# Retention values turned by plain transposes, their means taken by ScalarE and subtracted by VectorE

**Trace summary.** The page is one execution under the profiler, slowest core; times in us unless marked ns, Lnnn a source line. Parts: engine busy times, 40 slices in busy tenths (PEclk is TensorE's granted clock), DMA queues, the critical chain, the costliest instruction groups (busy, mean ns, idle before and its releaser), DMA issues.

```text
span 1312.6 us, 17811 instructions
## 1 busy us (share of the span) xinstructions
PE 1289.9 (98%) x6708; PEld 1096.7 (84%) x6708; DVE 947.3 (72%) x1475; ACT 590.4 (45%) x926; POOL 345.8 (26%) x254
## 2 busy tenths in 40 slices
PE   8999999999999999999999999999999999999997
PEld 7788888778887888888888888888888988888886
DVE  7776655876687668888678888786785577777663
ACT  3533222321264346666422586653352577734441
POOL 0000200055520014655434221122115322221122
PEclk9999999999999999999999999999999999999998
DMA  9846666546635710111343212223432112211111
GB/s 290 275 145 197 188 199 196 158 145 201 185 96 169 221 61 21 41 53 49 97 138 119 113 65 78 83 67 114 142 111 101 61 65 69 93 64 65 65 64 65
DMA packets 54725, 155.17 MB, mean 118 GB/s; under 512 B 7152, under 2 KB 30832, under 8 KB 44016
## 3 DMA queue, kind: packets, MB, share of 16 engines
q1 hardware_dynamic: 54640, 154.04, 37.8%
HBM read 151.92 MB, written 2.10 MB: 117 GB/s over the span
## 4 chain that ended last, share of the span: by engine, by line
PE 83%; DVE 7%; issue 4%; ACT 3%; SPq 2%; POOL 1%; DMA 1%; DVEq 0%; POOLq 0%; ACTq 0%
PE bank L1052 24%; PE bank L1054 23%; PE bank L1053 23%; PE bank L1428 2%; PE bank L1413 1%; PE bank L1432 1%; PE bank L1301 1%; DVE keep L2602 1%; PE bank L1604 1%; SPq L957 1%; ACT w_hi L1651 1%; PE bank L1631 1%; PE bank L1629 1%; PE bank L1401 1%; PE bank L1400 1%
## 5 line engine op out<-in xcount | busy, mean ns | idle before, releaser
L1052 PE MATMUL bank<-h_lo,w_hi 128*128 128x512 f32 (+1 forms) x1048 | 401.2, 383 | 2.6 <-DVE w_lo L1996 1.8
L1054 PE MATMUL bank<-h_hi,w_hi 128*128 128x512 f32 (+1 forms) x1048 | 396.3, 378 | 0.0
L1053 PE MATMUL bank<-h_hi,w_lo 128*128 128x512 f32 (+1 forms) x1048 | 396.0, 378 | 0.0
L1996 DVE TENSOR_TENSOR w_lo<-w_raw,w_hi 128x2048 fp32r<-128x2048 f32 (+2 forms) x88 | 200.3, 2276 | 76.7 <-ACT w_hi L1651 76.0
L1052 PEld LDWEIGHTS bank<-h_lo,w_hi 128*128 128x128 f32 x1048 | 197.2, 188 | 39.6 <-issue 2.5
L1054 PEld LDWEIGHTS bank<-h_hi,w_hi 128*128 128x128 f32 x1048 | 197.1, 188 | 37.1
L1053 PEld LDWEIGHTS bank<-h_hi,w_lo 128*128 128x128 f32 x1048 | 197.3, 188 | 35.9 <-issue 0.5
L1651 ACT ACTIVATE w_hi<-w_raw 128x2048 fp32r<-128x2048 f32 (+2 forms) x87 | 159.1, 1829 | 90.1 <-PE bank L1054 74.0
L2024 DVE SCALAR_TENSOR_TENSOR acc<-ada_raw,cond_four,acc 128x1024 f32<-128x1024 f32 x62 | 86.9, 1401 | 3.3
L1779 ACT ACTIVATE tmp<-bank 128x512 f32<-128x512 f32 x48 | 28.5, 596 | 79.6 <-PE bank L1054 78.3
L2602 DVE TENSOR_TENSOR_SCAN keep<-keep,rmats 128x127 f32<-128x127 f32 (+2 forms) x64 | 57.8, 942 | 1.0
(11 more groups left out here) (366 smaller groups left out, 2669.8 us busy)
## 6 DMA issues: line engine op xcount, KB each, us to landing
w_raw<-wt SPq DMA_DIRECT2D x78, 1024.0 KB, 5.4
ada_raw<-adat SPq DMA_DIRECT2D x256, 128.0 KB, 3.0
ada_first<-adat SPq DMA_DIRECT2D x8, 1024.0 KB, 7.9
ada_raw<-adat SPq DMA_DIRECT2D x32, 256.0 KB, 5.6
w_raw<-wt SPq DMA_DIRECT2D x8, 640.0 KB, 4.0
spare_raw<-wt SPq DMA_DIRECT2D x3, 1024.0 KB, 5.4
x<-xt SPq DMA_DIRECT2D x8, 256.0 KB, 7.9
w_raw<-wt SPq DMA_DIRECT2D x16, 128.0 KB, 4.0
```

What stands on the lines that cost most here:

```text
L1052: pe.matmul(dst, ah, bl, start=start, stop=False, skip_group_check=True)
L1053: pe.matmul(dst, al, bh, start=False, stop=False, skip_group_check=True)
L1054: return pe.matmul(dst, ah, bh, start=False, stop=stop, skip_group_check=True)
L1996: dve.tensor_tensor(w_lo[wb[T]][:, 0:n], w_raw[wb[T]][:, 0:n], f(w_hi[wb[T]][:, 0:n]), ALU.subtract).then_inc(w_lo_done, 1)
```

**Starting point.**

| what | value |
|---|---|
| median of 3 runs | 1313.23 us (1312.03 to 1318.74) |
| the profiled execution | 1314.54 us, span 1312.6 us |
| TensorE (PE) busy | 1289.9 us, 98% |
| VectorE (DVE) busy | 947.3 us, 72% |
| ScalarE (ACT) busy | 590.4 us, 45% |
| GpSimd (POOL) busy | 345.8 us, 26% |
| mean granted TensorE clock | 0.996 |
| chain that ended last | PE 83%, DVE 7%, issue 4%, ACT 3% |

**Reference program.**

```python
def retention(q, k, v):
    ...
    scores = jnp.einsum('bhncd,bhnmd->bhncm', qc, kc) * dmask[None, :, None]
    o_inner = jnp.einsum('bhncm,bhnme->bhnce', scores, vc)
    ...
    o = (o_inner + o_cross).reshape(b, h, s, v.shape[-1])
    mu = jnp.mean(o, axis=-1, keepdims=True)
    var = jnp.mean(jnp.square(o - mu), axis=-1, keepdims=True)
    return (o - mu) * lax.rsqrt(var + EPS)
```

**Modification.** For retention units the turn becomes the plain transpose that the other units have. ScalarE empties the bank in four activations of 128x128, each with a running sum into v_sum. VectorE then adds -1/128 of the sum to tmp, in place, rounds it to av_hi, and writes av_lo. GpSimd's cast goes. ScalarE waits, from the second such unit on, until VectorE has read the sums of the unit before.

```diff
--- before.py
+++ after.py
@@ -367,7 +367,7 @@
                 steps.append(dict(op="att_out", l=l, u=a, g=base + a))
             if u == 7:
                 steps.append(dict(op="mix_split", l=l, high=range(2), low=range(4)))
-            chunk("VT", None, l=l, u=u, g=base + u, tmp=u >= SP_PAIRS, cast=u >= SP_PAIRS)
+            chunk("VT", None, l=l, u=u, g=base + u, tmp=u >= SP_PAIRS)
             after_tile(T)
             if u == 7:
                 steps.append(dict(op="mix_split", l=l, high=range(2, 6), low=range(4, 6)))
@@ -472,6 +472,7 @@
         st_p = place("st_p", [P, NB], F32)
         st_rho = place("st_rho", [P, NB], F32)
         v_stats = place("v_stats", [P, 2, 6], F32)
+        v_sum = place("v_sum", [P, NB], F32)
         v_mv = place("v_mv", [P, 2, 2], F32)
         v_sd = place("v_sd", [P, 2], F32)
         v_rs = place("v_rs", [P, 2], F32)
@@ -595,7 +596,6 @@
 
         ident = mats[:, MAT["ident"]:MAT["ident"] + P]
         ones = mats[:, MAT["ones"]:MAT["ones"] + P]
-        center = mats[:, MAT["center"]:MAT["center"] + P]
         strict = mats[:, MAT["strict"]:MAT["strict"] + P]
 
         floors = rmats[:].rearrange("p a b -> p (a b)").bitcast(F32)
@@ -929,6 +929,7 @@
             if C in SPLIT_POST:
                 eng.wait_ge(post_done, SPLIT_POST[C])
 
+        SUMS_READ = {b["C"]: a["post"] for a, b in itertools.pairwise(d for d in kinds if d["kind"] == "VT")}
         POST_VT_BEFORE = {}
         before = None
         post_of = {}
@@ -1309,11 +1310,7 @@
                     pe.wait_ge(chunk_taken, taken(C - 1))
                     for b in range(NB):
                         o, v = dst[:, b * P:(b + 1) * P], v_raw[:, b * P:(b + 1) * P]
-                        if d["u"] < SP_PAIRS:
-                            ins = pe.transpose(o, v, ident)
-                        else:
-
-                            ins = pe.matmul(o, v, center, start=True, stop=True)
+                        ins = pe.transpose(o, v, ident)
                 else:
                     order = MIX_ORDER if kind in ("OUT2", "OUT3") else range(DC)
                     for i, k in enumerate(order):
@@ -1767,6 +1764,14 @@
                     dst = qkv[:, d["n"], :]
                 elif kind == "SZ":
                     func, dst = ACT.Silu, sz[:, d["n"], :]
+                elif kind == "VT":
+                    if d["g"] > SP_PAIRS:
+                        act.wait_ge(post_done, SUMS_READ[C])
+                    for b in range(NB):
+                        w = slice(b * P, (b + 1) * P)
+                        ins = act.activation(dst[:, w], src[:, w], ACT.Identity, accum_out=v_sum[:, b:b + 1])
+                    ins.then_inc(chunk_taken, 1)
+                    return
                 elif kind == "AV":
                     if d["g"] >= 1:
                         act.wait_ge(post_done, POST_VT_BEFORE[d["C"]])
@@ -2153,9 +2158,12 @@
                     lo, hi = (ak_lo, ak_hi) if kind == "AK" else (aq_lo, aq_hi)
                     ins = dve.tensor_tensor(lo, rot_y[:], f(hi), ALU.subtract)
                 elif kind == "VT":
-                    dve.wait_ge(cast_done, d["cast"] + 1)
-                    ins = dve.tensor_tensor(av_lo[:].rearrange("p b r -> p (b r)"), t,
-                                            f(av_hi[:].rearrange("p b r -> p (b r)")), ALU.subtract)
+                    t = t.rearrange("p (b r) -> p b r", b=NB)
+                    link(dve.scalar_tensor_tensor(t, v_sum[:].unsqueeze(2).broadcast_to([P, NB, P]), -1.0 / P, t,
+                                                  ALU.mult, ALU.add))
+                    wait_unit_out(dve, d["g"] - 1)
+                    link(dve.tensor_scalar(av_hi[:], t, 1.0, None, ALU.mult))
+                    ins = dve.tensor_tensor(av_lo[:], t, f(av_hi[:]), ALU.subtract)
                 ins.then_inc(post_done, 1)
 
             def out_add(d):
@@ -2741,9 +2749,6 @@
                         elif kind in ("AQ", "AK"):
                             wait_unit_scores(pool, d["g"] - 1)
                             ins = cast(ak_hi if kind == "AK" else aq_hi, rot_y[:])
-                        elif kind == "VT":
-                            wait_unit_out(pool, d["g"] - 1)
-                            ins = cast(av_hi[:].rearrange("p b r -> p (b r)"), t)
                         ins.then_inc(cast_done, 1)
                     if kind[:3] == "OUT" and not d.get("halves"):
                         pool.wait_ge(post_done, d["post"])
```

**Estimate beforehand.** TensorE, busy 98% of the span, was taken to bound the kernel; -6 x 0.46 + 4.8 gave +2 us, nearer zero or below if ScalarE's pieces are cheap. The forecast was 1313.8 us, range 1309.5 to 1317.5.

**After the run.** Change in run time: +0.2%.

The changed kernel takes 1317.01 us (median of 20 runs, 1313.07 to 1323.42); the kernel before takes 1314.53 us (median of 20 runs). The ratio is 1.002, 95% interval 1.0011 to 1.003: some 2.5 us slower. The profiled execution of the changed kernel is one of its long ones, 1321.3 us with a span of 1319.5 us, so the two spans, 6.9 us apart, may not be subtracted to find the cost of the change; the stages have to be compared.

A forecast was written before the change was run, and what follows sets the result against it.

The forecast's parts named there:

- its sum: Whole kernel: six units each save 0.46 us, stops at u = 7 add 4.8 us, together +2 us.
- What TensorE saves: Retention turns of the last two layers: plain turns take 0.45 to 0.5 us less in each of eight units, 3.7 us.
- Six units paid by the wait that goes: Six of eight units: VectorE's two added passes, 0.7 to 0.8 us each, are covered by its vanished wait behind GpSimd's cast.
- The stop at u = 7: Last retention unit, both layers: later emptying and two passes delay sp_lo about 1.0 + 1.4 us, 2 x 2.4 = 4.8 us.

**Why the prediction came out right, and where its sum was off.**

**The main cause.** The kernel became 2.5 us slower (ratio 1.002, 1.0011 to 1.003) because in the last retention unit of both layers, u = 7, VectorE delivers sp_lo, the low part of the unit's scores, some 2.2 us after TensorE wants it, and because TensorE's clock often falls behind such a stop. TensorE stopped there for 2.17 to 2.19 us, twice, in all four traces of kernels that have the change at u = 7. With u = 7 alone put back the kernel took 0.9977 of the time before (0.9963 to 0.9992), with u = 7 alone changed 1.0035 (1.0018 to 1.0051). Two errors of the prediction nearly cancelled: it put the stops too high, and it left the clock out.

**What TensorE saves: right per turn.** The prediction put a plain turn at 0.45 to 0.5 us less (the two rows that it names, 0.89 and 0.35 us, differ by 0.54 us); TensorE's start times, compared with those of the kernel before, fell by 0.41 to 0.48 us at a turn. It also said that u = 7 would swallow its own saving, and counted six. With only the turns changed, 1.2 us of some 3.5 us reached the end (ratio 0.9993, 0.9983 to 1.0004): TensorE had already been waiting for sp_lo at u = 4 and u = 7 of the third layer, and the saving became a longer wait. In the whole change the saving at u = 4 does arrive, since VectorE no longer stands behind GpSimd's cast: with u = 7 put back, the part from the first retention unit to the end was 2.8 us shorter, where the prediction had 6 x 0.46 = 2.8 us. That the two agree to a tenth is partly luck, for six turns gave 2.7 us, and two waits for sp_lo moved by 0.3 us down and 0.2 us up.

**Six units paid by the wait that goes: right.** Two more passes of VectorE in units 4 to 6 cost TensorE nothing in any trace; at u = 4 of the third layer its wait for sp_lo fell from 0.59 us to between 0.23 and 0.28 us.

**The stop at u = 7: right in place, too large in size.** Predicted was a delay of 1.0 us by ScalarE's later emptying and 1.4 us by the two passes, 2.4 us a layer. Measured in the last layer: the next h_lo (the low part of the projection's input, VectorE's work just before the new passes) starts 0.54 us later against ScalarE's preceding work (four pieces hold ScalarE for 1.00 us instead of 0.47), and the chain up to sp_lo grows by 1.11 us, with 0.43 us for the rounding to av_hi where the prediction had 0.7 to 0.8. That is 1.65 us. The stop reads 2.18 us because TensorE also arrives 0.46 us earlier by its turn. Net of that turn, u = 7 costs 1.5 to 1.65 us a layer.

The Trainium skill, page "VectorE: DVE Perf Modes", section "Mode 2×_2P — use both read ports for one tensor", says that an operation with a single tensor source in SBUF can read it through both ports and give two results a cycle, and that one with two tensors cannot. The trace agrees in direction: 0.43 us for the rounding against 0.69 us for the two-tensor passes of the same shape. It bears on which pass is cheap to hand to VectorE; with the measured 0.43 us the sum's stops would have been 0.3 us shorter each.

**The omitted term: what a stop does to the clock.** The sum with measured sizes gives 2 x 1.5 to 1.65 - 2.8 = +0.2 to +0.5 us, and the first trace of the changed kernel shows +0.1 us from the first retention unit to the end. Without an effect on the clock the change is thus nearly neutral, but the median is 2.5 us up. The traces show where more comes from. In the four traces that have the stops, eight stops of 2.2 us in all, TensorE kept its full clock of 2.4 GHz behind three of them and fell to the lower level, 1.2 GHz, behind five; products of 128x512 then took 0.63 instead of 0.39 to 0.40 us, and each fall cost 1.45 to 1.6 us more. Two stops an execution, five falls in eight, 1.55 us each: 1.9 us on average, as an estimate from these few traces. The three traces that have all eight units changed show it without an average: with no fall, one and two the changed part grew by 0.1, 1.6 and 3.1 us. Stops of 1.03 and 1.09 us, in the kernel with the turns alone, had no fall behind them.

The mean granted clock of each execution says the same of many more executions. It was 0.9948 on average in 56 executions of kernels with the two stops, 0.9959 in 34 of the three kernels that have a part of the change but not the stops, and 0.9963 in 58 of the kernel before. TensorE is busy 98% of the time, so 0.0015 less of the clock is 0.0015 of 1317 us, 2.0 us, as an estimate. With the 0.1 us that comes to 2.1 of the measured 2.5 us; the interval of the ratio, 1.4 to 3.9 us, is wider than what is missing. What a fall costs is read from the traces. That a stop brings it about is argued from the place: between 430 and 1300 us the eight traces show the lower level at five places, each at the end of one of the eight stops or right behind it.

The Trainium skill, page "TensorE: Matmul & The Clock Gate", section "What's actually happening", says that TensorE has two clocks, 1.2 GHz behind idling and 2.4 GHz when busy, and that the same kernel runs a different number of products at the lower one from run to run. That passage on the number is about a kernel's start. The trace agrees on the two levels, and shows differing outcomes behind a stop too: the same program, stopped 2.18 and 2.19 us at the same two places, fell twice in one execution and not at all in another.

So the forecast of 1313.8 us (range 1309.5 to 1317.5, "within 0.5%" at 0.87) held 1317.01 us near its upper edge, and the direction of its sum, +2 us on the time before, was right; the forecast itself lay only 0.6 us above the 1313.23 us known at that time. That the sum came near the measured +2.5 us is luck, by offsetting errors: the stops were put some 1.6 us too high in all, and their effect on the clock, some 2 us, was left out.

**What stays open.** A wait for one split weight tile at 412 us, long before the retention units, was 1.85 to 1.86 us in two traces, with the full clock behind it, and 2.5 us in two and 3.3 us in four, with the lower level behind it. Of the 6.8 us by which the first trace of the changed kernel was late before any changed instruction ran, 5.4 us arose around it. It was long with the tiles moved and with them in place, and with tiles moved it was also short. The kernel with nothing but v_sum placed took 1.0013 of the time before (1.0002 to 1.0023), without a loss in the retention units. A small side effect on the earlier stages is therefore not ruled out.

**What to carry to other kernels.**

Before moving work from a slow idle engine to a faster busy one, look at every place where the chain through the busy engine ends last: here the move gained 2.8 us in six units and lost more than that in two, where VectorE had no gap, and keeping the old way for those two gave 0.9977 instead of 1.002. A saving on the bounding engine counts only where it does not arrive early at something that it already waits for; look at each wait behind the saving, even one of 0.2 us. Price a new stop of TensorE by more than its length once it is as long as those that show a fall of the clock in your own traces, and take more than one trace, since one may miss it; the mean granted clock over many executions shows it without a trace.

**What the runs showed of the hardware that was not expected.**

A stop of 2.2 us of TensorE, between stretches in which it was busy all the time, was followed in five cases of eight by a fall to 1.2 GHz, with the first product behind the stop or a few products later. Between 430 and 1300 us the eight traces show the lower level at those five places alone. A long stop is not the only way to it: in the kernel before, and in the second trace of the changed one, the clock fell at 356 us with no gap of TensorE over 0.41 us in the 15 us ahead, while the other six traces, with the same gap, kept it. This is the kernel before:

```profile
356.00:360.00 4.00, 4.00 (x23) 0.57 0.01 2
```

ScalarE's sum along a row comes as an instruction of its own. An activation of 128x128 with its read of 128x1 repeats every 0.25 us, four of them 1.00 us, where one activation of 128x512 took 0.47 us to the next start.

VectorE's rounding of 128x512 took 0.43 us in six of eight units. At u = 4 of both layers, where it ran at the same time as a GpSimd product, it took 1.40 us, and GpSimd's own time was 1.79 us where it was 1.29 us before:

```profile
896.20 1.79 POOL L2759 TENSOR_TENSOR mixf<-o_sum,ag 128x512 f32<-128x512 f32 x1 [2.13 <-DVE o_sum L2665]
...
896.87 1.40 DVE L2165 TENSOR_SCALAR av_hi<-tmp 128x512 fp32r<-128x512 f32 x1
```

These lines are from the changed kernel at u = 4 of the third layer; the last layer and the other three traces with a changed u = 4 show the same 1.40 us. TensorE's wait at u = 4 was shorter than before all the same.
